# Two instruction streams placed by readiness, earlier input transposes, and an output norm folded into its transposition, in a pooling/GLA decoder step

### Which function is being tuned?

```python
def trunk(x, pool_ctx, gla_S, pos, ...):
    for i in range(DEPTH):                       # 4 layers
        h = rmsnorm(x, norm_mix[i])
        j = i // 2
        if i % 2 == 0:
            y, c = pool_mixer(h, pool_ctx[j], pos, pool_w[j], pool_scale[j])
        else:
            y, S = gla_mixer(h, gla_S[j], ...)
        x = x + y
        x = x + swiglu(rmsnorm(x, norm_ffn[i]), ffn_w1[i], ffn_w3[i], ffn_w2[i])
    return rmsnorm(x, norm_final), ...

def pool_mixer(u, ctx, pos, w_pool, scale):      # windows 2, 4, 8, 16, one per 256 channels
    sums = cs[t] - cs[t - w]                     # trailing sum of w rows (cs: running sum)
    diff = sums / min(pos + 1, w) - u
    return einsum('btgc,gcd->btgd', diff, w_pool) * scale, last 15 rows

def rmsnorm(x, g):
    return x * rsqrt(mean(x * x, axis=-1) + EPS) * g

def swiglu(h, w1, w3, w2):                       # D_MODEL 1024, D_FF 2816
    return (silu(h @ w1) * (h @ w3)) @ w2
```

### Which lines change?

The order of steps in `merge`: when no side step is taken by the old rule, each ready side step's time is estimated, and the earliest goes ahead of the main step if that one would wait longer. The squares of a norm become four steps, each released when its pair of channel chunks is finished (`xm`), and in the pooling layer they are woven between the mixer's last steps. All input tiles are transposed in f32, tiles 2 and 3 between the pooling chunks of tile 0, and `pump_all` moves from behind the first of these chunks to behind the eighth. A window of 2 rows becomes one subtraction (previous row minus this one, with the factor 0.5 put into the scale vector). The FFN blocks are 6, 8, 8 chunks instead of 8, 8, 6, and the first block of each phase goes tile by tile. The final norm squares by pairs, transposes `xT` against a diagonal of the gains instead of the identity, before or beside the statistics, and multiplies by each token's 1/rms when the result leaves PSUM.

```diff
--- before.py
+++ after.py
@@ -456,13 +456,21 @@
         free = qm and all(n in have for n in qm[0].need)
         pick = None
         if heads:
-            if not free:
-                pick = heads[0] if len(heads) == 1 else min(heads, key=lambda s: (max(dry(s, False), now), s.seq))
-            elif max(P.at["dve"], P.at["act"]) <= now + behind:
+            if free and max(P.at["dve"], P.at["act"]) <= now + behind:
                 for s in heads:
                     if dry(s, False) <= now + slack:
                         pick = s
                         break
+            if pick is None:
+                cand = []
+                for s in heads:
+                    t = max(dry(s, False), now)
+                    if not free or P.work > 0.0:
+                        cand.append((t, s.seq, s))
+                if cand:
+                    t, _, s = min(cand)
+                    if not free or t + slack < dry(qm[0], False):
+                        pick = s
         if pick is None:
             assert free, (qm and qm[0].need, [q[0].need for q in lanes.values() if q])
             pick = qm.popleft()
@@ -627,12 +635,15 @@
         memset("dve", AL[:, :], 1.0)
         gnh = vecs[:, V_GNW:V_GNW + 16]
         ts1("dve", gnh, gnh, 0.5, ALU.mult)
+        for j in range(2):
+            ps2 = vecs[:, V_PSC + j * 8:V_PSC + j * 8 + 2]
+            ts1("dve", ps2, ps2, 0.5, ALU.mult)
 
         fring = Ring(P, [s[:, :] for s in fslots])
         gring = Ring(P, [s[:, :] for s in gslots])
 
         def blocks_of(p):
-            sizes = {1: (6, 8, 8), 8: (6, 6, 6, 4)}.get(p, (8, 8, 6))
+            sizes = (6, 6, 6, 4) if p == 8 else (6, 8, 8)
             return [(sum(sizes[:i]), g) for i, g in enumerate(sizes)]
 
         def plan_ffn(p, l):
@@ -716,13 +727,7 @@
                 for c in cs:
                     mm(got["b"][:, 0:n], onesb[:, :], hT[:, c, t0:t0 + n], start=(c == 0), stop=(c == NCH - 1))
 
-            def s1():
-                sq(0)
-                sq(2)
-
             def s2():
-                sq(4)
-                sq(6)
                 got["b"] = banks.get()
                 ones(range(0, 4))
 
@@ -733,7 +738,15 @@
                 act(rs[:, 0:n], rs[:, 0:n], AF.Exp, scale=-0.5)
                 banks.put(got["b"])
                 got["rs"] = rs
-            return [Step(s1, need, urgent=True, lane=lane), Step(s2, lane=lane), Step(s3, lane=lane)]
+            return [Step(lambda c=c: sq(c), [("xm",) + k[1:] + (c + 1,) for k in need], lane=lane) for c in (0, 2, 4, 6)] + [
+                Step(s2, lane=lane), Step(s3, lane=lane)]
+
+        def weave(body, tail):
+            at = len(body) - 4
+            out = body[:at + 2]
+            for i in range(2):
+                out += [tail[i], body[at + 2 + i]]
+            return out + tail[2:]
 
         def norm_steps(t, gbase, need=(), give=(), lane=0):
             t0, n = STS[t]
@@ -822,7 +835,7 @@
                 abs_ = {(pr, t): [x for jj in range(2) for x in ab(bi, c0, pr, jj, t, t == tiles[-1] and jj == 1)]
                         for pr in range(g // 2) for t in tiles}
                 ys = {(m, t): yy(bi, g, m, t, t == tiles[-1] and (m % 2 == 1),
-                                 [("x", l, t)] if final and m == NCH - 1 else ())
+                                 ([("xm", l, t, m)] + [("x", l, t)] * (m == NCH - 1)) if final else ())
                       for m in range(NCH) for t in tiles}
                 if p == 8 and final:
                     for t in tiles:
@@ -834,12 +847,15 @@
                     for t in (0, 1):
                         for pr in range(g // 2):
                             steps += abs_[pr, t]
-                    steps += [ys[m, t] for t in (0, 1) for m in range(NCH)]
+                        steps += [ys[m, t] for m in range(NCH)]
                     for pr in range(g // 2):
                         steps += abs_[pr, SAMPLE]
                     steps += [ys[m, SAMPLE] for m in range(NCH)]
                     continue
-                order = [(pr, t) for pr in range(g // 2) for t in tiles]
+                if bi == 0:
+                    order = [(pr, t) for t in tiles for pr in range(g // 2)]
+                else:
+                    order = [(pr, t) for pr in range(g // 2) for t in tiles]
                 for o_ in order:
                     steps += abs_[o_]
                 if final:
@@ -869,7 +885,7 @@
         def input_steps(si):
             t0, n = STS[si]
             steps = []
-            plain = si in HALVES[0]
+            plain = True
 
             def one(t):
                 io, hi, lo = iobuf[t % 2], ihi[t % 2], ilo[t % 2]
@@ -951,6 +967,11 @@
                     stt(Eb[:, 16:16 + n], xT[:, c, t0:t0 + n], vcol(V_MIX + l * 8, c), rs[:, 0:n],
                         ALU.mult, ALU.mult)
                     cp("pool", HAL[:, c, :], Eb[:, n:n + 16])
+                    if w == 2:
+                        if si == 0:
+                            cp("dve", Eb[:, 15:16], Eb[:, 16:17])
+                        tt("dve", hT[:, c, t0:t0 + n], Eb[:, 15:15 + n], Eb[:, 16:16 + n], ALU.subtract)
+                        return
                     scan(Wb[:, 0:n], Eb[:, 16:16 + n], Eb[:, 16 - w:16 - w + n],
                          0.0 if si == 0 else WL[:, c:c + 1], ALU.add, ALU.subtract)
                     if si < 3:
@@ -993,6 +1014,10 @@
                     rs = got["rs"]
                     stt(USc[:, :], xT[:, c, t0:t0 + n], vcol(V_MIX + l * 8, c), rs[:, 0:n], ALU.mult, ALU.mult)
                     cp("pool", ES[:, :, 15:23], USc[:, :].rearrange("p (b t) -> p b t", b=16))
+                    if w == 2:
+                        tt("dve", hT[:, c, t0:t0 + n].rearrange("p (b t) -> p b t", b=16), ES[:, :, 14:22],
+                           ES[:, :, 15:23], ALU.subtract)
+                        return
                     scan(SWN[:, :], ESF[:, 16:384], ESF[:, 16 - w:384 - w], 0.0, ALU.add, ALU.subtract)
                     stt(hT[:, c, t0:t0 + n].rearrange("p (b t) -> p b t", b=16), SW3[:, :, 15:23], 1.0 / w,
                         ES[:, :, 15:23], ALU.mult, ALU.subtract)
@@ -1035,8 +1060,11 @@
             steps = []
             for t in HALVES[half]:
                 need = [("x", l - 1, t)] if l > 0 else []
-                steps += pool_sample_steps(l, need) if t == SAMPLE else pool_prompt_steps(l, t, need)
-                steps += norm_steps(t, V_FFN + l * 8, give=[("fn", l, t)])
+                ns = norm_steps(t, V_FFN + l * 8, give=[("fn", l, t)])
+                if t == SAMPLE:
+                    steps += pool_sample_steps(l, need) + ns
+                else:
+                    steps += weave(pool_prompt_steps(l, t, need), ns)
             if half == 1:
                 steps.append(pool_out(l // 2))
             return steps
@@ -1366,43 +1394,92 @@
                 st(A.get("r1"), lane=PR)
                 st(es[6], lane=SS)
                 st(Bu.get("w1"), lane=BA)
+                ns = [None] * 3
+                if Bu and Bu["h"] == 3:
+                    ns = norm_steps(Bu["t"], V_FFN + l * 8, give=[("fn", l, Bu["t"])], lane=BA)
+                    steps.append(ns[0])
                 st(es[7], lane=SS)
                 st(A.get("tr"), lane=PR)
                 st(Bu.get("w2"), lane=BA)
+                steps.extend(ns[1:2] if ns[1] else [])
                 st(A.get("a"), lane=PR)
                 st(N.get("g2"), urgent=True, lane=PR)
                 st(Bu.get("w3"), lane=BA)
                 st(A.get("d"), lane=PR)
-                if Bu and Bu["h"] == 3:
-                    steps.extend(norm_steps(Bu["t"], V_FFN + l * 8, give=[("fn", l, Bu["t"])], lane=BA))
+                steps.extend(ns[2:] if ns[2] else [])
             return steps
 
         FA = Area(0)
-        ystg = [FA.f(1024) for _ in range(2)]
+        ystg = [FA.f(1024) for _ in range(6)]
+        dg = FA.f(1024).rearrange("p (c n) -> p c n", c=8)
+        rst = [FA.f(32) for _ in range(2)]
 
         def final_steps(half):
             steps = []
+
+            def gains():
+                for c in range(NCH):
+                    ts1("dve", dg[:, c, :], ident, vcol(V_FIN, c), ALU.mult)
+            if half == 0:
+                steps.append(Step(gains))
+
+            def tile(t):
+                t0, n = STS[t]
+                nt = n // 128
+                rs = rst[t % 2]
+                got = {}
+
+                def sq(c):
+                    act(hT[:, c:c + 2, t0:t0 + n], xT[:, c:c + 2, t0:t0 + n], AF.Square, scale=1.0 / 32.0)
+
+                def stat():
+                    b = banks.get()
+                    for x in range(nt):
+                        for c in range(NCH):
+                            mm(b[:, x * 8:x * 8 + 8], hT[:, c, t0 + x * 128:t0 + (x + 1) * 128], onesb[:, 0:8],
+                               start=(c == 0), stop=(c == NCH - 1))
+                    act(rs[:, 0:nt * 8], b[:, 0:nt * 8], AF.Ln, bias=EPS)
```

(73 more changed lines are left out.)

### Where does the old version spend its time?

How to read it: one execution, slowest core, us unless ns; L and a number is a source line. 1 busy time by engine, 2 the same in 40 slices (tenths; PEclk the granted TensorE clock), 3 DMA queues, 4 the chain that set the end, 5 groups by cost and what they waited for, 6 DMA issues and landing times.

```text
span 2891.1 us, 40307 instructions; the slowest of 8 cores (2874.9 to 2891.1 us)
## 1 busy us (share of the span) xinstructions
PE 2779.9 (96%) x16192; PEld 1433.8 (50%) x16192; DVE 1620.3 (56%) x2770; ACT 1071.2 (37%) x1747; POOL 440.6 (15%) x623
## 2 busy tenths in 40 slices
PE   3789999999989999999999999999998999999998
PEld 2355545555535555544444555545544555556445
DVE  2753675566565666477447324656567565743333
ACT  2322435343465444133123214434356444414003
POOL 3111221121111111132112110111111110001110
PEclk7799999999989999999999999999999999999999
DMA  8049364778564556455654554568765464445661
GB/s 144 21 80 125 52 80 56 134 108 118 103 106 68 68 69 94 59 73 73 81 66 59 79 70 55 73 114 128 109 110 100 61 82 53 54 58 111 90 83 67
DMA packets 408598, 241.05 MB, mean 83 GB/s; under 512 B 44958, under 2 KB 398654, under 8 KB 408380
## 3 DMA queue, kind: packets, MB, share of 16 engines
q0 software_dynamic: 365936, 181.70, 50.6%
q1 hardware_dynamic: 42044, 56.50, 6.1%
q10 hardware_dynamic: 432, 0.29, 0.0%
HBM read 392.20 MB, written 28.83 MB: 146 GB/s over the span
## 4 chain that ended last, share of the span: by engine, by line
PE 90%; DVE 4%; ACT 2%; DMA 2%; issue 1%; POOL 0%; SPq 0%; ACTq 0%; DVEq 0%
PE ps L562 90%; DVE hT L594 1%; DMA arena<-xin 1%; DVE arena L599 1%; ACT hT L577 1%; DMA ngs<-arena 1%; ACT arena L577 1%; DVE xT L594 1%; DVE arena L594 1%; ACT L577 0%; DVE gb L584 0%; ACT rstd L577 0%; SPq L614 0%; DVE arena L584 0%; POOL fslot L614 0%
## 5 line engine op out<-in xcount | busy, mean ns | idle before, releaser
L562 PE MATMUL ps<-hT,fslot 128*128 128x512 bf16 (+1 forms) x7040 | 1359.6, 350 | 23.2 <-DVE hT L594 20.2
L562 PEld LDWEIGHTS ps<-hT,fslot 128*128 128x128 bf16 x7040 | 633.6, 99 | 687.7 <-DVE hT L594 44.2
L562 PE MATMUL ps<-gb,fslot 128*128 128x512 bf16 (+1 forms) x3376 | 649.0, 349 | 3.0 <-DVE gb L584 2.7
L577 ACT ACTIVATE fth<-ps 128x512 f32<-128x512 f32 (+1 forms) x440 | 231.7, 531 | 883.1 <-PE ps L562 807.1
L584 DVE TENSOR_TENSOR gb<-fth,ps 128x512 bf16<-128x512 f32 (+1 forms) x440 | 266.1, 607 | 494.6 <-PE ps L562 468.3
L614 POOL DMA_DIRECT2D fslot<-ffn_w x270 | 234.8, 871 | 1640.1 <-PE ps L562 1609.3
L562 PEld LDWEIGHTS ps<-gb,fslot 128*128 128x128 bf16 x3376 | 302.5, 98 | 320.3 <-issue 5.8
L584 DVE TENSOR_TENSOR xT<-ps,xT 128x512 f32<-128x512 f32 (+1 forms) x576 | 325.4, 607 | 134.0 <-PE ps L562 133.7
L577 ACT ACTIVATE arena<-arena 128x256 f32<-128x256 f32 (+4 forms) x432 | 215.7, 533 | 350.3 <-DVE arena L599 116.4
L562 PE MATMUL ps<-hT,gslot 128*128 128x512 bf16 (+1 forms) x1440 | 289.2, 351 | 38.9 <-DVE hT L584 35.3
L577 ACT ACTIVATE arena<-ps 128x512 f32<-128x512 f32 (+5 forms) x410 | 211.0, 538 | 302.1 <-PE ps L562 274.3
(11 more groups left out here) (59 smaller groups left out, 1409.0 us busy)
## 6 DMA issues: line engine op xcount, KB each, us to landing
fslot<-ffn_w POOLq DMA_DIRECT2D x234, 512.0 KB, 7.1
gslot<-gla_w_in POOLq DMA_DIRECT2D x32, 512.0 KB, 7.1
arena<-sg_in SPq DMA_DIRECT2D x64, 256.0 KB
ngs<-arena SPq DMA_DIRECT2D x64, 256.0 KB
fslot<-ffn_w POOLq DMA_DIRECT2D x36, 384.0 KB, 6.1
arena<-xin SPq DMA_DIRECT2D x17, 512.0 KB
y<-arena SPq DMA_DIRECT2D x17, 512.0 KB
gslot<-gla_w_in POOLq DMA_DIRECT2D x32, 256.0 KB, 6.4
```

What stands on the lines that cost most here:

```text
L562: return P.add("pe", lambda e: e.matmul(out, lhsT, rhs, start=start, stop=stop), reads=[lhsT, rhs], writes=[out], took=max(k, 128) / 2400. ...
L577: return P.add("act", lambda e: e.activation(out, in_, func, bias=bias, scale=scale), reads=reads, writes=[out], took=took)
```

### How fast was the old version?

| | before |
|---|---|
| time, median of 3 (us) | 2894.46 (2888.89 to 2896.44) |
| the profiled execution's own time (us) | 2892.66 |
| its span in the trace, slowest core (us) | 2891.1 |
| TensorE busy | 2779.9 us (96%) |
| TensorE weight loads (overlapping) | 1433.8 us (50%) |
| VectorE busy | 1620.3 us (56%) |
| ScalarE busy | 1071.2 us (37%) |
| GpSimd busy | 440.6 us (15%) |
| HBM read, written | 392.20 MB, 28.83 MB |

### What did the forecast say?

The prediction took TensorE to bound the kernel, busy 2779.9 of 2891.1 us. Its terms, 22 + 4 + 10 + 6 + 4 = 46 us, gave a forecast of 2850 us, range 2824 to 2880.

### Faster or slower?

Faster: a run takes 1.3% less time than it did.

| | before | after |
|---|---|---|
| time, median (us) | 2893.85 | 2855.27 |
| ratio, 95% interval | | 0.9866 (0.9852 to 0.9880) |
| profiled execution's own time (us) | 2892.66 | 2855.17 |
| its span, slowest core (us) | 2891.1 | 2853.6 |
| granted TensorE clock, mean | 0.974 | 0.985 |

What follows compares the result with a forecast made beforehand.

Steps and rivals of the forecast that it cites:

- The start: Kernel's beginning: first FFN matmuls earlier, the wait for the second tile filled, transposes moved; counted 22, 4 and 10 us.
- the earlier first FFN matmul: Start: weight-load call behind tile 0's eight chunks frees about 29 us for the first tile; 22 us net.
- filling the wait for the second tile: Start: tile 0's down projection fills the wait for the second tile; counted 4 us.
- moved transposes: Start: tiles 2 and 3 transposed while TensorE has nothing else to do; counted 10 us.
- The passages between layers: Middle, 17.2 us idle between 720 and 1440: earlier squares and side steps give back 6 us over all layers.
- squares that start by pairs: Norms: squaring each pair as finished, not after all eight column blocks; shares the 6 us with side steps.
- side steps that go ahead: Middle: a side step goes ahead when the main stream isn't ready; shares the 6 us with the squares.
- The tail: Behind the last residual addition, 20.4 us: transposing before statistics removes scalings and part of the squares; 4 us.
- the simpler window of two rows: Two-row pooling window: saves VectorE time, mostly off the path; no term in the sum.
- The danger named: First block of every phase: weight slots held, down projection's weights late, 5 to 8 us each; about 2905 us, slower 0.05.

Runs made afterwards that it cites:

- the start alone: Kernel before with all inputs transposed in f32 between tile 0's pooling chunks and the ring-filling call behind the eighth chunk; ratio 0.9964, 10 us faster.

### Why was the prediction right?

The time was right: 2850 us forecast, 2855.27 measured, against 2893.85 before. The sum behind it was not: its largest term was far too big and another far too small, and the two errors cancelled. The main cause of the gain is the new placement rule together with the new FFN blocks (6, 8, 8 chunks, the first block tile by tile): these two alone, put into the old kernel, took 24 us off (2869 us against 2893 beside it).

**The start, forecast 36 us (22 for the earlier first FFN matmul, 4 for filling the wait for the second tile, 10 for moved transposes), measured 10.** The mechanism was right. The first FFN matmul moved from 90.68 to 63.69 us, 27 us, and at equal TensorE work the new kernel was 50.8 us ahead at 141 us. The step that failed was to take this lead as kept. By 235 us only 15.9 us of it were left, and with the start alone the old kernel gained 10 us. I had read in the old trace that pooling waits for GpSimd while it issues weight loads, and counted on the moved call to end it. It ended it for tile 0 only. The same queue held tile 1's chunks (GpSimd is free at 76.3 us) and then tile 2's, whose copies of 16 columns came behind loads issued from 182.9 to 201.2 us; that cost TensorE a single wait of 14.9 us. In the old kernel tile 2 was not yet transposed at that time, so nothing stood behind those loads. With the copies on ScalarE and everything else as changed, the wait was gone, the kernel took about 2830 us (ratio to the old kernel 0.9767, the change alone 0.9866), and 33.4 us of the lead were left at 235 us, near the 36 forecast. The other part of the loss is not the queue's: the second tile's matmuls were in full run only 9.5 us earlier than before (121.25 against 130.72), and with the copies on ScalarE its first one came just 2.2 us earlier still (114.38 against 116.62). What holds that tile stays open.

**The passages between layers, forecast 6 us, measured 24 for rule and blocks together.** I gave this term to squares that start by pairs and to side steps that go ahead. With the squares released only when the whole tile is done, the time was no worse (ratio 0.9840), so that step of the forecast earned nothing that shows. The rule alone made the old kernel 9 us slower (1.0030). I had named the tile-first order only as a danger. In the old order each weight pair of a phase's first block is used for tile 0, then tile 1, then the sample, so after the first pair's four groups of matmuls the main stream needs the second tile's norm. Tile by tile, it has all three pairs of tile 0, 12 groups or 96 matmuls, about 21 us of TensorE work, before it needs the second tile. This is the work that a rule of readiness can put between the steps of the norms. From 760 to 900 us TensorE was busy for 126.0 us with the rule alone, for 134.7 with rule and blocks (before 124.5). This account is read from the order of the steps, and TensorE's waits for normed activations in that passage fit it: 9.1 us in the old kernel, 9.2 with the rule alone, 8.0 in the changed kernel with the old rule but the new blocks, 2.2 with rule and blocks. What the runs show is that the rule needs another part of the change, and that the new blocks are enough for it. They don't show whether the blocks need the rule: the old kernel with the new blocks and the old rule wasn't tried. An estimate says that the blocks alone would not earn the 24 us: everything but the rule took 20 to 25 us off, of which start and tail account for 16, so that 3 to 8 us are left for the blocks and the rest. Nor were the sizes of the blocks and their order taken apart.

**The tail, forecast 4 us, measured 6.3:** from the last residual addition's start to the end 14.8 us instead of 21.1. No run took it alone, and none the simpler window of two rows, which the forecast put off the path.

**The clock.** It was not in the sum, which counted idle time alone. In the passage from 840 to 860 us the old kernel, whose TensorE had been idle for 6.2 of the 40 us before, had it at a granted 0.55, close to the lower of its two levels, 1.2 of 2.4 GHz, where the new one has 1.00:

```profile
840.00:860.00 20.00, 14.53 (x56) 4.75 (x57) 13.86 (x21) 9.70 (x17) 2.81 (x4) 0.55 0.51 118
```

```profile
840.00:860.00 20.00, 19.47 (x111) 9.13 (x108) 12.58 (x22) 11.31 (x20) 0.00 (x0) 1.00 0.26 80
```

The first line is of the kernel before, the second of the kernel after; behind the length of the window stands TensorE's busy time, and the last three numbers are the granted clock, the DMA share and GB/s. A filled hole is worth its idle time and the slow matmuls behind it, and here the second part is about as large as the first. The full-speed durations of all matmuls add up (estimated from the columns of each) to about 2700 us in the old kernel, in the changed one and in the old one with rule and blocks. Yet of the 37.5 us between the spans of the old and the changed kernel, TensorE's idle time gives 20.4 and its busy time 17.1. With rule and blocks alone the span is 23.7 us shorter, of which 9.1 are idle time (111.2 to 102.1 us) and 14.6 busy time (2779.9 to 2765.3 us). So, on these cores, more of this gain is matmuls that no longer run slowly than holes that were filled, and a forecast from idle time alone had to come out too low there.

**The danger named, weight slots held by the tile-first order at 5 to 8 us in each of six phases,** came out small. In the kernel after, TensorE waited for a weight load once, for 2.6 us; in the kernel with rule and blocks alone twice, 8.7 us together.

Start alone 10, rule and blocks alone 24, tail 6: together 40 us for 38.6 measured, which leaves nothing for the other parts. The parts are not independent, though (the rule is worth -9 us taken first and 14 to 19 taken last), so this sum is a coincidence to some us and no proof that nothing is missing.

### What carries over to other kernels?

A lead won at one place is worth what is left of it at the next: compare traces at equal work done, in several places, before a term goes into the sum. If an engine issues loads, nothing that another engine waits for should stand in its queue, however small; moving the loads only moves the hole. Price a hole in TensorE's work by its idle time and by the slow matmuls around it, read from the granted clock of the stretch. And a greedy placement rule is worth only as much as the order gives it to choose from, so a rule and an order have to be judged together.

### What did the runs show of the hardware?

GpSimd issues loads with gaps between them and runs nothing else in the gaps. In the kernel after, it issued six from 182.90 to 200.35 us, 0.87 us each, with 1.8 to 4.3 us between two of them, and the first copy behind them ran at 201.22 us. The DMA share of that window was 1.14, so the loads may come at the pace of the transfers, but the profile names a cause for one of the five gaps only (TensorE, 1.82 us). When the rings were first filled, from 43.9 to 76.3 us, with no slot in use, there were gaps of up to 8.84 us too. The Trainium skill, "PSUM — Partial Sum Buffer", section "Engine vs sequencer instructions", has the queues of ScalarE, VectorE and GpSimdE as strictly first in, first out, and this trace agrees. The Trainium skill, "Perfetto Trace Analysis", section "DMA Instruction — SWDGE (GPSIMD)", says that what the profiler shows of such a load ends when its descriptors are written, and that more descriptors may be generated than fit in their buffer. That the buffer was full is therefore a possible reason for the gaps, but no run here shows it.

The granted clock of TensorE can make up more of a change than its idle time: with rule and blocks alone, 14.6 of 23.7 us were busy time that went away at the same matmul work, and in the passage from 760 to 900 us the granted clock was 0.96 against 0.88.
